# A macaron layer on eight cores: own rows gathered on ScalarE and formed in PSUM, four early raw slots in x's memory, key copies on ScalarE

**Trace summary.** How to read it: one execution, slowest core, us unless ns; L and a number is a source line. 1 busy time by engine, 2 the same in 40 slices (tenths; PEclk the granted TensorE clock), 3 DMA queues, 4 the chain that set the end, 5 groups by cost and what they waited for, 6 DMA issues and landing times.

```text
span 707.4 us, 7916 instructions; the slowest of 8 cores (702.8 to 707.4 us)
## 1 busy us (share of the span) xinstructions
PE 695.7 (98%) x2967; PEld 515.5 (73%) x2967; DVE 388.8 (55%) x614; ACT 249.2 (35%) x321; POOL 225.6 (32%) x99
## 2 busy tenths in 40 slices
PE   9999999999999999999999889999999999999996
PEld 5878888888888888888887756777777655566664
DVE  5558564645555461111212755776654576888896
ACT  5622222222222222221223143533322344655575
POOL 0235444444534434344344445453442000000000
PEclk9899999999999999999999999999999999999999
DMA  8632322323222232322222463444656299999994
GB/s 238 218 119 65 115 89 90 106 87 106 89 90 89 83 108 82 93 98 85 98 89 90 133 183 123 178 171 134 221 183 237 94 306 338 341 320 335 325 334 162
DMA packets 33910, 113.99 MB, mean 161 GB/s; under 512 B 4432, under 2 KB 5168, under 8 KB 33872
## 3 DMA queue, kind: packets, MB, share of 16 engines
q1 hardware_dynamic: 31936, 110.66, 48.2%
q10 hardware_dynamic: 1936, 2.82, 1.2%
HBM read 112.38 MB, written 1.18 MB: 161 GB/s over the span
## 4 chain that ended last, share of the span: by engine, by line
PE 88%; DMA 7%; DVE 2%; issue 1%; ACT 1%; POOL 0%; SPq 0%; ACTq 0%; DVEq 0%
PE bank L666 85%; DMA raw<-f 5%; PE norm_bank L666 1%; DVE wL L1207 1%; DMA kst_s<-ck_t 1%; DMA raw<-mix 1%; PE bank L747 0%; PE bank L928 0%; DVE kst_s L1198 0%; POOL wL L660 0%; ACT wH L1010 0%; PE bank L897 0%; PE bank L889 0%; SPq L624 0%; DVE vtmp L1407 0%
## 5 line engine op out<-in xcount | busy, mean ns | idle before, releaser
L660 POOL TENSOR_TENSOR wL<-raw,wH 128x1024 fp32r<-128x1024 f32 (+1 forms) x93 | 223.0, 2404 | 309.7 <-ACT wH L1010 309.6
L1010 ACT ACTIVATE wH<-raw 128x1024 fp32r<-128x1024 f32 (+1 forms) x161 | 166.9, 1045 | 213.7 <-PE bank L666 122.2
L666 PE MATMUL bank<-hH,wH 128*128 128x512 f32 (+2 forms) x424 | 169.6, 400 | 2.2 <-POOL wL L660 2.2
L666 PE MATMUL bank<-hL,wH 128*128 128x512 f32 (+2 forms) x424 | 166.8, 393 | 0.0
L666 PE MATMUL bank<-hH,wL 128*128 128x512 f32 (+1 forms) x416 | 163.6, 393 | 0.0
L666 PEld LDWEIGHTS bank<-hH,wH 128*128 128x128 f32 (+1 forms) x424 | 80.2, 189 | 23.3 <-issue 4.3
L666 PEld LDWEIGHTS bank<-hL,wH 128*128 128x128 f32 (+1 forms) x424 | 80.3, 189 | 19.6 <-issue 1.0
L666 PEld LDWEIGHTS bank<-hH,wL 128*128 128x128 f32 x416 | 79.0, 190 | 18.5
L1207 DVE TENSOR_TENSOR wL<-raw,wH 128x1024 fp32r<-128x1024 f32 x68 | 81.6, 1223 | 17.3 <-ACT wH L1010 16.1
L666 PE MATMUL bank<-wH,hO 128*96 128x512 f32 x204 | 70.3, 426 | 0.2 <-DVE wL L1207 0.2
L666 PE MATMUL bank<-hidH,wH 128*128 128x512 f32 x176 | 69.8, 396 | 0.0
(11 more groups left out here) (265 smaller groups left out, 743.1 us busy)
## 6 DMA issues: line engine op xcount, KB each, us to landing
raw<-mix SPq DMA_DIRECT2D x74, 512.0 KB, 5.4
raw<-f SPq DMA_DIRECT2D x66, 512.0 KB, 17.4
raw<-f1i SPq DMA_DIRECT2D x38, 512.0 KB, 3.8
raw<-f1o SPq DMA_DIRECT2D x16, 448.0 KB, 3.3
raw<-f1o SPq DMA_DIRECT2D x8, 512.0 KB, 3.6
oraw<-open SPq DMA_DIRECT2D x7, 384.0 KB, 8.9
xT<-x SPq DMA_DIRECT2D x8, 256.0 KB, 8.6
tab<-table ACTq DMA_DIRECT2D x1, 674.5 KB, 6.9
```

Of the source, the lines that this page charges most:

```text
L660: pool.tensor_tensor(low[:, 0:n], raw[RAW_SLOT[u][0]][:, 0:n], high[:, 0:n].bitcast(F32), ALU.subtract).then_inc(s_low_pool, 1)
L666: return pe.matmul(out, lhsT, rhs, start=start, stop=stop, skip_group_check=True)
L1010: act.activation(wH[s][:, 0:n], raw[RAW_SLOT[u][0]][:, 0:n], ACT.Copy).then_inc(s_wH, 1)
```

**Starting point.**

- time, median of 3: 709.1 us (708.06 to 710.03)
- the profiled execution: 709.23 us; span of its slowest core 707.4 us
- spans of the cores: 702.8 to 707.4 us
- mean granted clock of the cores: 0.987 to 1.000
- PE busy: 695.7 us (98%)
- VectorE, ScalarE, GpSimd busy: 388.8, 249.2, 225.6 us (55%, 35%, 32%)
- HBM read: 112.38 MB, 161 GB/s over the span
- chain that ended last: PE 88%, DMA 7%, DVE 2%

**Computes.**

```python
def half_swiglu(x, norm_g, w_in, w_out):
    h = rmsnorm(x, norm_g)
    gate, up = jnp.split(h @ w_in, 2, axis=-1)          # D_FF = 2816
    return x + 0.5 * ((jax.nn.silu(gate) * up) @ w_out)

def token_mixing(...):
    h = rmsnorm(x, norm_g)
    gq, gk, gv, gr, glr, sq, sk, sv, gate_gla, gate_swa = in_projection(h, w_in)
    # GLA: 4 heads, S_t = diag(alpha_t) S_{t-1} + k_t^T v_t, o_t = q_t S_t
    # SWA: 16 query heads on 2 key heads, window of 128 keys, sinks, cached keys for the sample
    merged = sigmoid(gate_gla) * (o_gla @ w_br_gla) + sigmoid(gate_swa) * (o_swa @ w_br_swa)
    return x + merged @ w_out, s_gla, k_keep, v_keep

x = half_swiglu(x, *ffn1);  x, ... = token_mixing(x, *mix);  x = half_swiglu(x, *ffn2);  y = rmsnorm(x, norm_final)
```

**Patch.** The gain times own rows of x are gathered on ScalarE into a new tile xg, one tile of x after each step of the first FFN's output. In the step RS ScalarE also gathers the own columns of rstd into PSUM, and VectorE forms the normed own rows in two PSUM banks and splits them from there. The copies of the keys move from VectorE's step SK0 to a new step KS on ScalarE, behind LG0. Four further raw slots, in the memory of x, are in use from unit SQ0.2 to the unit before GV1; the first load into each waits until x has been read. A memset in the same memory moves from the step HO to the step GP, behind the last unit that used these slots. The last turn (HT) of FFN 2 moves from behind the third unit of the output weights to behind the sixth.

```diff
-    u("GK0", ("XI", 1), ("VK", 0), ("LG", 0))
+    u("GK0", ("XI", 1), ("VK", 0), ("LG", 0), ("KS", 0))
...
             part("F2O", q, i, KF // KT_UNIT)
-            if (q, i) == (0, 2):
+            if (q, i) == (0, 5):
                 add("HT", NF2 - 1)
...
+EARLY = [*GROWN[1], RAW_FIRST[-1]]
+U_EARLY, U_EARLY_END = UNITS_OF["SQ", 0][2], UNITS_OF["GV", 1][0]
...
+RAW_SLOT = slots({
+    0: (range(RAW), (), None),
+    U_EARLY: (EARLY, (), "x"),
+    U_EARLY_END: ((), EARLY, None),
...
+}, OPENING)
...
+                if opened == "x":
+                    sp.wait_ge(s_h, 2 * KD)
+                    sp.wait_ge(s_xf, 1)
+                elif opened is not None:
+                    sp.wait_ge(*emptied(*opened, 2 if opened[0] in TWO_BLOCKS else 1))
                 sp.dma_start(raw[s][:, 0:n], src).then_inc(s_raw[s], 16)
...
                     square(1, name)
+                    gain = vec[:, G_MIX + name:G_MIX + name + 1]
+                    act.activation(xg[:, name, 0:OWN], xT[:, name, PRE:T], ACT.Copy, scale=gain)
+                    act.activation(xg[:, name, OWN:NO], xT[:, name, S0:W0], ACT.Copy, scale=gain)
...
                 elif kind == "RS":
                     all_rstd(1)
+                    act.wait_ge(s_rstd, 2)
+                    act.activation(rstd_own[:, 0:OWN], rstd[:, PRE:T], ACT.Copy)
+                    act.activation(rstd_own[:, OWN:NO], rstd[:, S0:W0], ACT.Copy).then_inc(s_rstd_own, 1)
...
+                elif kind == "KS":
+                    act.wait_ge(*emptied("SK", 0))
+                    act.wait_ge(s_mixin, 16 * 3)
+                    for g in range(SKV):
+                        rows = slice(g * SHD, (g + 1) * SHD)
+                        act.activation(kst_o[rows, g, :], kT[rows, 0:KEYS_O], ACT.Copy)
+                        m = act.activation(kst_s[rows, g, WIN:KEYS_S], kT[rows, KEYS_O:NWIN], ACT.Copy)
+                    m.then_inc(s_kst, 1)
...
-                    if kind == "SK":
-                        dve.wait_ge(s_mixin, 16 * 3)
-                        for g in range(SKV):
-                            rows = slice(g * SHD, (g + 1) * SHD)
-                            copy(kst_o[rows, g, :], kT[rows, 0:KEYS_O])
-                            m = copy(kst_s[rows, g, WIN:KEYS_S], kT[rows, KEYS_O:NWIN])
-                        m.then_inc(s_kst, 1)
...
                 elif kind == "HO":
-                    normed(slice(0, OWN), slice(PRE, T))
-                    link(normed(slice(OWN, NO), slice(S0, W0)))
-                    link(dve.tensor_tensor(osum[:, :, :], osum[:, :, :], vec[:, G_MIX:G_MIX + KD].unsqueeze(2)
-                                           .broadcast_to([P, KD, NO]), ALU.mult))
+                    dve.wait_ge(s_rstd_own, 1)
+                    for q in range(NB):
+                        own = banks[RING + q][:, 0:4 * NO].rearrange("p (k t) -> p k t", k=4)
+                        m = dve.tensor_tensor(own, xg[:, 4 * q:4 * q + 4],
+                                              rstd_own.unsqueeze(1).broadcast_to([P, 4, NO]), ALU.mult)
+                    link(m)
...
-                    link(dve.memset(lev[:, 0, :, OWN:NO], MASKED))
...
                 elif kind == "GP":
+                    dve.wait_ge(s_unit, U_EARLY_LAST + 1)
+                    link(dve.memset(lev[:, 0, :, OWN:NO], MASKED))
```

More of the change, by code:

```diff
@@ L124 @@
 WINDOWED = ("SK", "SV")
-NO_BLOCK = ("RS", "HO", "VO", "OH", "GM", "SP", "LA", "DE", "KD", "EX", "GP", "GE", "GX", "OQ", "GN", "TH", "NM", "GO")
+NO_BLOCK = ("RS", "HO", "VO", "OH", "GM", "SP", "KS", "LA", "DE", "KD", "EX", "GP", "GE", "GX", "OQ", "GN", "TH", "NM", "GO")
 TWO_BLOCKS = ("VT", "OX")
@@ L239, with slots @@
 FIRST, WARM = OPEN + WPARTS, 6
-def slots(grow, none=()):
-    found, last, turns, free, size = [], {}, {}, [], 0
+def slots(changes, none=()):
+    found, last, turns, free, gate = [], {}, {}, [], {}
     for u in range(N_UNITS):
-        if u in grow:
-            free[0:0] = range(size, size + grow[u])
-            size += grow[u]
+        if u in changes:
+            more, fewer, opened = changes[u]
+            free[0:0] = more
+            free = [s for s in free if s not in fewer]
+            gate.update((s, opened) for s in more)
         if u in none:
@@ L256, in slots @@
         turns[s] = turns.get(s, 0) + 1
-        found.append((s, last.get(s), turns[s]))
+        found.append((s, last.get(s), turns[s], gate.pop(s, None)))
         last[s] = u
     return found
-U_GROW = UNITS_OF["GB", 1][2], UNITS_OF["GA", 0][2], UNITS_OF["BG", 0][0], UNITS_OF["BG", 0][2]
-FREED_BY = (("AV", NSTEP - 1), ("LV", GH - 1), ("PS", GH - 1), ("OX", GH - 1))
+RAW_FIRST = [RAW + sum(RAW_GROWN[:i]) for i in range(len(RAW_GROWN) + 1)]
+GROWN = [range(RAW_FIRST[i], RAW_FIRST[i + 1]) for i in range(len(RAW_GROWN))]
+EARLY = [*GROWN[1], RAW_FIRST[-1]]
+U_EARLY, U_EARLY_END = UNITS_OF["SQ", 0][2], UNITS_OF["GV", 1][0]
 U_LATE = UNITS_OF["BS", 0][0]
 OPENING = set(range(OPEN))
-RAW_SLOT = slots({0: RAW, **dict(zip(U_GROW, RAW_GROWN))}, OPENING)
-PART_SLOT = slots({0: WPARTS, U_LATE: WPARTS_LATE}, NATIVE | OPENING)
+RAW_SLOT = slots({
+    0: (range(RAW), (), None),
+    U_EARLY: (EARLY, (), "x"),
+    U_EARLY_END: ((), EARLY, None),
+    UNITS_OF["GB", 1][2]: (GROWN[0], (), ("AV", NSTEP - 1)),
+    UNITS_OF["GA", 0][2]: (GROWN[1], (), ("LV", GH - 1)),
+    UNITS_OF["BG", 0][0]: (GROWN[2], (), ("PS", GH - 1)),
+    UNITS_OF["BG", 0][2]: (GROWN[3], (), ("OX", GH - 1)),
+}, OPENING)
+U_EARLY_LAST = max(u for u in range(U_EARLY, U_EARLY_END) if RAW_SLOT[u][0] in EARLY)
+PART_SLOT = slots({0: (range(WPARTS), (), None), U_LATE: (range(WPARTS, WPARTS + WPARTS_LATE), (), None)},
+                  NATIVE | OPENING)
 SPLIT_RANK = [sum(v not in NATIVE for v in range(OPEN, u + 1)) for u in range(N_UNITS)]
@@ L432, in build @@
                 for s in range(RAW_GROWN[3])]
+        raw += [instead(X + RAW_GROWN[1] * UC * 4, f"raw{len(raw)}", [P, UC])]
         r = Region(H, HSIZE)
@@ L447, in build @@
         qtok = junk
+        xg = instead(SQS + GDV * 4, "xg", [P, KD, NO])
         hidt = Region(FP, 2 * T * 4).place("hidt", [NO, 2, HB])
@@ L468, in build @@
         sqs = (banks[RING + 1], norm_bank), banks[RING:RING + 2]
+        rstd_own = banks[RING][:, 4 * NO:5 * NO]
         s_const = sem("s_const")
@@ L474, in build @@
         s_open_first = sem("s_open_first")
-        s_raw = [sem(f"s_raw{i}") for i in range(RAW + sum(RAW_GROWN))]
+        s_raw = [sem(f"s_raw{i}") for i in range(RAW + sum(RAW_GROWN) + 1)]
         s_wH = sem("s_wH")
@@ L503, in build @@
         s_rstd = sem("s_rstd")
+        s_rstd_own = sem("s_rstd_own")
         s_tanh = sem("s_tanh")
@@ L536, in arrived @@
         def arrived(u):
-            s, _, turn = RAW_SLOT[u]
+            s, _, turn, _ = RAW_SLOT[u]
             return s_raw[s], 16 * turn
@@ L600, in load @@
             def load(u):
-                s, prev, _ = RAW_SLOT[u]
+                s, prev, _, opened = RAW_SLOT[u]
                 n = unit_cols(u)
@@ L618, in load @@
                     sp.wait_ge(*parted(prev))
-                elif s >= RAW:
-                    grown = [i for i in range(len(RAW_GROWN)) if s >= RAW + sum(RAW_GROWN[:i])][-1]
-                    sp.wait_ge(*emptied(*FREED_BY[grown], 2 if FREED_BY[grown][0] in TWO_BLOCKS else 1))
+                if opened == "x":
[3 more added lines that the diff above has]
+                    sp.wait_ge(*emptied(*opened, 2 if opened[0] in TWO_BLOCKS else 1))
                 sp.dma_start(raw[s][:, 0:n], src).then_inc(s_raw[s], 16)
@@ L994, in split @@
                     return
-                s, prev, _ = PART_SLOT[u]
+                s, prev, _, _ = PART_SLOT[u]
                 n = unit_cols(u)
@@ L1241, in all_parts @@
                                   ).then_inc(signal, 1)
[L1243 to L1247, removed]
             def gather(dst, src, last=None):
@@ L1514, in _ @@
                 elif kind == "HO":
-                    normed(slice(0, OWN), slice(PRE, T))
-                    link(normed(slice(OWN, NO), slice(S0, W0)))
-                    link(dve.tensor_tensor(osum[:, :, :], osum[:, :, :], vec[:, G_MIX:G_MIX + KD].unsqueeze(2)
-                                           .broadcast_to([P, KD, NO]), ALU.mult))
+                    dve.wait_ge(s_rstd_own, 1)
                     for q in range(NB):
+                        own = banks[RING + q][:, 0:4 * NO].rearrange("p (k t) -> p k t", k=4)
[3 more added lines that the diff above has]
+                    for q in range(NB):
+                        own = banks[RING + q][:, 0:4 * NO].rearrange("p (k t) -> p k t", k=4)
                         k = slice(2 * q * KT_UNIT, (2 * q + 1) * KT_UNIT)
[L1521 to L1524, removed]
+                        link(copy(hO[:, k, 0], own[:, 0:KT_UNIT]))
+                        dve.tensor_tensor(hO[:, k, 1], own[:, 0:KT_UNIT], hO[:, k, 0].bitcast(F32), ALU.subtract)
```

(2 more changed lines are left out.)

**Forecast.** TensorE was taken to bound the kernel, so only its losses around the entry to the mixing part could be won: 1.9 + 2.2 + 0.4 (part of the clock) = 4.5 us, giving 704.7 us, from 702.4 to 707.4.

**Outcome.** The edit saved 0.66% of the run time.

| | before | after |
|---|---|---|
| time, median | 708.85 us (708.06 to 725.98, 6 runs) | 703.85 us (703.18 to 706.18, 6 runs) |
| ratio to before | | 0.9934, 95% interval 0.9916 to 0.9952 |
| the profiled execution | 709.23 us | 704.0 us |
| spans of the cores | 702.8 to 707.4 us | 698.9 to 702.1 us |
| mean granted clock of the cores | 0.987 to 1.000 | 0.998 to 1.000 |

The account below looks back on a forecast made before the run.

Parts of the forecast that it names:

- The two waits: Entry to the mixing part: TensorE's waits for the values (vw), 1.9 us, and a weight unit's low half, 2.2 us, both go.
- The clock: After the second wait: granted clock 0.69 for 5 us, about 1.5 us lost, gone in most executions; 0.4 us counted.
- The last stretch: Near the end: transfers run at 0.94 of their time, but should move forward as TensorE's progress frees their buffers; no size.
- The smaller VectorE chain and the later turn: VectorE's own rows and the later turn in FFN 2: they lie beside the path and are given 0.2 us.
- The other side: Last stage: transfers whose start doesn't move make TensorE wait, and extra ScalarE work delays some splits; 709.5 us.

**Why the prediction was right, and where its steps missed.**

The forecast was 704.7 us (702.4 to 707.4), faster; the kernel takes 703.85 us, a ratio of 0.9934 (0.9916 to 0.9952). The main cause is as forecast: TensorE no longer starves at the entry to the mixing part. From the normalisation's rstd to the end of GK2, the third block of the keys of the GLA part, the eight cores took 37.2 us in the median (up to 39.7) and now take 32.9 us on every one; TensorE's wait for the values of the window (1.0 to 1.9 us over the cores) and its wait for the low half of GK2's weights (1.6 to 2.8 us) are gone. That the total fits, 4.5 us forecast and 4.7 us measured between the medians of 708.59 and 703.85 us, is in part luck: a clock term that was too small and 1.1 us that came back in a later stretch cancel. The sum also leaves out the 0.2 us that the prediction grants to the rest of the change, and its two waits are those of core 6, the slowest of its execution in part because its granted clock had been 0.81 early in the first FFN.

- **The two waits would go, 1.9 and 2.2 us on the slowest core.** Right. But the sum treated them as two independent terms, and the traces show that each lengthens when only the other is treated. Beside the kernel before, the changed kernel stood at 1.0020 (1.0004 to 1.0035) with neither main part, at 0.9994 (0.9980 to 1.0007) with the early slots but the copies on VectorE, at 0.9983 (0.9972 to 0.9994) with the copies on ScalarE but no early slots, and at 0.9934 with both. So one part takes 0.26% or 0.37% off, and both take off 0.86%. By the times alone this excess over the sum (0.23%, 1.6 us) isn't shown, as the four intervals together leave about 0.3% open; in the entry of one execution of each it is 2.0 us (39.4 us with neither, 36.8 and 37.5 with one, 32.9 with both). In the kernel before, the copies moved alone gave 0.9990 (0.9978 to 1.0003). Two things are behind this interplay. Without the slots, TensorE comes to GK2 earlier while the unit lands hardly earlier, so the wait grows: with the copies moved alone from 1.6 to 2.8 us (median 1.8) to 1.9 to 4.6 us (median 3.0). Without the move of the copies, the early loads make the cached keys land later (VectorE idle for 7.2 to 9.8 us ahead of the first copy instead of 3.2 to 5.0), and the wait for the values grows to 1.8 to 3.2 us.
- **The clock, of which the sum took 0.4 us.** Too small. Behind these waits the granted clock often fell: on seven of eight cores without the early slots, on all eight with the copies moved alone, on none after the change. With the wait for GK2 filled by matmuls that nothing reads, the clock stayed at 1.00 and the entry took 36.0 us instead of 37.5. So one fall costs about 1.5 us. Before, the clock fell behind one wait on three of the eight profiled cores, and the time is that of the slowest core: in 22 of the 27 executions of the kernel before that the ratios use, the slowest core's mean granted clock was 0.995 or less, where the median of all its cores was 0.998, and in none of six after the change. On core 6 the two waits and one fall make 1.9 + 2.2 + 1.5 = 5.6 us, of the 6.5 us by which its entry got shorter (39.4 to 32.9).
- **The last stretch would move forward with the rest, since its transfers start when TensorE frees their buffers.** The starts did move: the first weight unit of FFN 2 was issued 14.3 us after the last step on the state before, and 14.3 to 14.6 us after the change. But it took 18.1 us from issue to landing (median of the cores), where it was 17.0 us. The branch and output projections took 39.2 us after and 38.1 us before, so 1.1 us came back. It was lost in waits of TensorE for VectorE's steps, 0.4 to 2.1 us in all on seven cores; the eighth had no such wait and took 38.0 us. On core 1, where it was most, these steps stand in VectorE's list behind units that ScalarE had just been waiting for. The waits of core 1 after the change, and ScalarE's start on the first weight unit of FFN 2:

```profile
PE bank L769 <- DVE mB L1455: 1.2, 1, 1.2
PE bank L688 <- DVE hO L1405: 0.9, 1, 0.9
```

```profile
588.64 1.06 ACT L1032 ACTIVATE wH<-raw 128x1024 fp32r<-128x1024 f32 x1 [2.34 <-DMA raw<-f]
```

  It isn't simply a price of TensorE coming earlier: the same stretch took 38.9 us with the copies alone and 38.8 without the early slots, and 38.1 and 38.0 in the kernel before and in the one with neither part, whose cores come to it furthest apart (5.8 and 8.0 us, against 0.7 us after the change). Why the transfers take longer was not tried; it stays open.
- **The smaller VectorE chain and the later turn, 0.2 us.** They bring nothing that can be measured. With both left in and the two main parts taken out the kernel stands at 1.0020 (1.0004 to 1.0035), a little slower than before. With the own rows formed as before and the rest of the change kept it is at 0.9939 (0.9913 to 0.9965). The gather of the own rows on ScalarE lets the loads into x's memory start before 390 us instead of near 400; the later start costs at most 1.6 us of wait for GK2, and the earlier one is what makes the keys late. In the stretch itself the gather is worth 1.1 us (34.0 against 32.9 us), which the time doesn't show clearly. FFN 2, where the turn was moved, took 99.6 us after and 99.8 before; the turn was not put back by itself, nor was the gather without the other parts.
- **The other side**, that the transfers of the last stage eat the gain and 709.5 us come out, did not happen: the late transfers started earlier with TensorE and gave back 1.1 us, not the whole, and TensorE's waits for low halves near the end rose on core 6 from 0.4 to 1.7 us.

The slow copies of the keys on VectorE went with GpSimd's work in every trace: on core 6 they took 2.19 and 2.33 us while GpSimd was working, and 0.25 and 0.17 us on core 4 of the kernel with the early slots and the copies on VectorE, where the keys landed after it. The Trainium skill, "SBUF — State Buffer", section "SBUF: two separate sides", states that VectorE and GpSimd lock a shared pair of ports for a whole instruction, when VectorE runs in a two-port mode, or has two inputs in SBUF while GpSimd reads SBUF. By that rule the multiplication of x by rstd, two SBUF inputs, should be held up too, and it should not be once rstd lies in PSUM; the traces agree, with 4.48 us for two with GpSimd at work (the copies moved alone, core 1) against 1.03 us for the two from xg and PSUM, also with GpSimd at work (the whole change, core 6).

**What to carry to other kernels.**

A wait of the limiting engine is not a term that can be struck off alone: ask when the data of its next wait land and whether the fix moves them, since here two waits some 20 us apart took from each other what the removal of one gave. Loads that are issued earlier also delay the small transfers that someone waits for, so take that wait off the path first. Where TensorE must wait for some 2 us, add the fall of the clock that often followed here, about 1.5 us, to the price, above all on many cores, where the slowest one counts.

**What the runs showed of the hardware.**

- The clock's fall follows the wait and is not certain behind it: before the change it fell behind waits of 1.7 to 2.8 us on three of eight cores and stayed up on another behind one of 2.8 us, with the copies moved alone behind waits of 1.9 to 4.6 us on all eight, and in the kernel with the copies on VectorE and the early slots it stayed up on one core behind a wait of 3.2 us. 11 matmuls into a bank that is overwritten later, in the wait for GK2, kept it up on all eight cores.
- In one execution of the kernel before, the granted clock was 0.81 on two of the eight cores between 16 and 31 us, with TensorE busy throughout, and 1.00 on the other six; why is not known.
- Small transfers issued by ScalarE are held up by large ones issued by SyncE: with the loads into the new slots running (DMA share 0.95 on core 6), the second load of cached keys took 9.9 us from issue to landing (median of the cores), and 5.4 us in the kernel that differs by the early slots alone; with the loads held until near 400 us and the key copies on ScalarE it took 4.0 us.
- The copy of 64x192 takes 0.25 us on VectorE alone, up to 2.4 us beside GpSimd, and 0.36 to 0.37 us on ScalarE, with GpSimd at work or not.
